# Reading z chunks straight from the accumulator in a Mamba-2 and mixture-of-experts layer

## The diff under test

A z chunk is no longer copied, halved, from its bank into `cv`. ScalarE's tanh reads the bank, with the factor one half as its scale, and VectorE's product in `store` reads the bank too, without the factor, so that `zs` holds twice its value before; `finish` multiplies by 0.5 in the product of scan and gate, which becomes a scalar_tensor_tensor. The bank of a z chunk is free when its product is done (`s_prod`) and no longer after the copy (`s_drain`); `s_drain` now counts only the six chunks with a convolution. TensorE's wait moves into `bank_free`.

```diff
             def tanh_of(g, n):
-                act.wait_ge(s_drain, NCH * g + (n + 1))
+                if CHUNKS[n][0] == "z":
+                    act.wait_ge(s_win, NCH * g + (n + 2))
+                    act.activation(th[:, n % 2, :], banks[(n + 1) % 2][:, 0:L], ACT.Tanh, scale=0.5).then_inc(s_th, 1)
+                    return
+                act.wait_ge(s_drain, NCONV * g + (CONV_AT[n] + 1))
...
-                dve.scalar_tensor_tensor(dst, src, 1.0, cv[:, n % 2, 0:w], ALU.add, ALU.mult).then_inc(s_prod, 1)
+                value = banks[(n + 1) % 2][:, 0:w] if kind == "z" else cv[:, n % 2, 0:w]
+                dve.scalar_tensor_tensor(dst, src, 1.0, value, ALU.add, ALU.mult).then_inc(s_prod, 1)
...
-                dve.tensor_tensor(ybuf[:, c % 2, :], ybuf[:, c % 2, :], zs[:, c, :], ALU.mult).then_inc(s_fin2, 1)
+                dve.scalar_tensor_tensor(ybuf[:, c % 2, :], ybuf[:, c % 2, :], 0.5, zs[:, c, :], ALU.mult, ALU.mult).then_inc(s_fin2, 1)
...
-                if kind == "z":
-                    dve.wait_ge(s_win, NCH * g + (n + 2))
-                    dve.wait_ge(s_prod, NCH * g + (n - 1))
-                    dve.tensor_scalar(cv[:, slot, 0:L], bank[:, 0:L], 0.5, None, ALU.mult).then_inc(s_drain, 1)
-                    return
...
                     if w and n == 4:
-                        drain(g, 4)
                         conv_lo(g, 6)
                         if ssd:
                             weights(s, 1)
...
-                    if w and n != 4 and not (isinstance(g, int) and g == 0 and n == 0):
+                    if w and n in CONV_AT and not (isinstance(g, int) and g == 0 and n == 0):
                         drain(g, n)
...
+            def bank_free(g, n):
+
+                before = (n - 2) % NCH
+                if CHUNKS[before][0] == "z":
+                    pe.wait_ge(s_prod, NCH * g + (before + 1))
+                else:
+                    pe.wait_ge(s_drain, NCONV * g + (CONV_AT[before] + (1 if n >= 2 else 1 - NCONV)))
...
-                            pe.wait_ge(s_drain, NCH * g + (n - 1))
+                            bank_free(g, n)
```

More of the change, by code:

```diff
@@ L1694, in out_tile @@
                 if q == 0:
-                    pe.wait_ge((s_drain, s_a2r, s_stev, s_fin1)[nb], (NCH * GROUPS, 1, GROUPS, IC)[nb])
+                    pe.wait_ge((s_drain, s_a2r, s_stev, s_fin1)[nb], (NCONV * GROUPS, 1, GROUPS, IC)[nb])
                 if q == 0 and nb == 1:
```

## The computation

```python
def project(h):
    z, xbc, dt = jnp.split(h @ w_in, [...], axis=-1)
    xbc = jax.nn.silu(centred_dwconv(xbc, conv_w, conv_b))
    xs, bm, cm = jnp.split(xbc, [...], axis=-1)
    dt = jax.nn.softplus(dt + dt_bias)
    return z, xs, bm, cm, dt
...
def finish(y, z):
    y = y.reshape(b, l, SSM_D_INNER)
    return rms_norm(y * jax.nn.silu(z), norm_g) @ w_out
```

## Baseline

| | before |
|---|---|
| time, median of 3 runs | 2176.81 us (2176.36 to 2181.66) |
| profiled execution, its own time | 2174.73 us |
| its span in the profile | 2173.2 us |
| TensorE matmuls (PE) busy | 1974.7 us, 91% |
| VectorE (DVE) busy | 1229.5 us, 57% |
| ScalarE (ACT) busy | 498.0 us, 23% |
| mean granted TensorE clock | 0.96 |

### Profiler output for the unedited kernel

One profiled execution on the slowest core, in us unless ns is written; L12 is line 12 of the kernel. 1 busy time (PEld: TensorE's weight loads), 2 busy tenths in 40 slices (PEclk: granted clock), 3 DMA queues, 4 the chain that ended last, 5 costly groups with the idle time before them and its releaser, 6 DMA issues.

```text
span 2173.2 us, 27626 instructions
## 1 busy us (share of the span) xinstructions
PE 1974.7 (91%) x10090; PEld 1222.7 (56%) x10090; DVE 1229.5 (57%) x1999; ACT 498.0 (23%) x577; POOL 153.9 (7%) x214
## 2 busy tenths in 40 slices
PE   5778999999999999989988899888989889999888
PEld 2368887878888887867877533333333333333332
DVE  2457898888888888887875533133323223332224
ACT  3232434333333342434444200000000000000000
POOL 0000010100000000000881000000000000000000
PEclk9789999999999999999999999999999999999999
DMA  9958676767676767678754699999999999999996
GB/s 354 319 163 265 182 234 174 239 177 240 181 224 202 216 195 229 196 229 284 268 181 161 272 426 425 427 425 426 428 426 426 427 425 427 428 426 426 427 425 268
DMA packets 294718, 666.68 MB, mean 307 GB/s; under 512 B 13505, under 2 KB 188001, under 8 KB 261009
## 3 DMA queue, kind: packets, MB, share of 16 engines
q1 hardware_dynamic: 285728, 639.45, 78.7%
q0 software_dynamic: 7984, 26.40, 3.6%
q10 hardware_dynamic: 960, 0.23, 0.1%
HBM read 655.40 MB, written 10.65 MB: 306 GB/s over the span
## 4 chain that ended last, share of the span: by engine, by line
DMA 29%; PE 17%; POOL 4%; DVE 1%; issue 1%; SPq 1%; ACT 0%; DVEq 0%; POOLq 0%
DMA wt<-in_moe_w_up 29%; PE bank L1849 12%; PE bank L1706 2%; POOL ysq L640 1%; POOL ysq L647 1%; POOL ysq L645 1%; PE bank L1874 1%; SPq L531 1%; PE bank L1813 0%; PE bank L1814 0%; PE bank L1831 0%; PE bank L1765 0%; PE bank L1758 0%; PE bank L1806 0%; DVE x L1483 0%
## 5 line engine op out<-in xcount | busy, mean ns | idle before, releaser
L1849 PE MATMUL bank<-wt,xe 128*64 128x512 f32 x1984 | 468.0, 627 | 82.3 <-DMA wt<-in_moe_w_up 82.3
L1483 DVE TENSOR_TENSOR x<-x,bank 128x512 f32<-128x512 f32 x256 | 158.5, 682 | 538.1 <-PE bank L1831 538.1
L1603 PE MATMUL bank<-hTh,whi 128*128 128x256 f32 (+1 forms) x1264 | 413.7, 347 | 8.5 <-ACT whi L708 5.9
L1604 PE MATMUL bank<-hTl,whi 128*128 128x256 f32 (+1 forms) x1264 | 407.2, 342 | 0.0
L1849 PEld LDWEIGHTS bank<-wt,xe 128*64 128x64 f32 x1984 | 164.8, 144 | 382.5 <-issue 382.5
L1603 PEld LDWEIGHTS bank<-hTh,whi 128*128 128x128 f32 x1264 | 245.8, 194 | 37.7 <-issue 6.1
L1604 PEld LDWEIGHTS bank<-hTl,whi 128*128 128x128 f32 x1264 | 245.9, 195 | 25.5
L1608 PE MATMUL bank<-hTh,wlo 128*128 128x256 f32 (+1 forms) x1264 | 231.2, 335 | 0.2 <-DVE wlo L959 0.2
L1874 PE MATMUL bank<-wt,hdn 128*64 128x512 f32 x1024 | 226.8, 595 | 1.4 <-DVE hdn L1495 1.4
L871 ACT ACTIVATE gsb<-bank 128x512 f32<-128x512 f32 x32 | 19.1, 597 | 838.0 <-PE bank L1849 838.0
L1608 PEld LDWEIGHTS bank<-hTh,wlo 128*128 128x128 f32 x1264 | 196.8, 190 | 24.7 <-DVE wlo L959 0.4
(11 more groups left out here) (304 smaller groups left out, 1836.0 us busy)
## 6 DMA issues: line engine op xcount, KB each, us to landing
wt<-in_moe_w_gate SPq DMA_DIRECT2D x64, 2048.0 KB, 16.6
wt<-in_moe_w_up SPq DMA_DIRECT2D x64, 2048.0 KB, 21.1
wt<-in_moe_w_down SPq DMA_DIRECT2D x64, 2048.0 KB, 18.5
raw<-in_ssm_w_in SPq DMA_DIRECT2D x80, 1024.0 KB, 5.8
raw<-in_ada_w SPq DMA_DIRECT2D x70, 1024.0 KB, 6.1
raw<-in_ssm_w_out SPq DMA_DIRECT2D x32, 1024.0 KB, 5.1
fr<-in_ada_w SPq DMA_DIRECT2D x26, 1024.0 KB, 11.3
bc<-cum_d POOLq DMA_DIRECT2D x32, 512.0 KB, 5.3
```

The source lines that it names most:

```text
L1483: dve.tensor_tensor(x1[:, tt, cols], x1[:, tt, cols], banks[(1, 3, 6, 7)[nb]][:, :], ALU.add).then_inc(s_acc2, 1)
L1603: pe.matmul(bank[:, 0:width], wh[:, k, :], hTh[:, k, 0:width], start=(k == 0), stop=False)
L1604: last = pe.matmul(bank[:, 0:width], wh[:, k, :], hTl[:, k, 0:width], start=False, stop=False)
L1849: last = pe.matmul(banks[0][SLOTS * h:SLOTS * h + SLOTS, :], rows[:, k, :], wt[2 * q + h][:, FF * i:FF * i + FF], start=(k == 0), stop=(k ...
```

## Timing with the edit

The edit cost 4.7% of the run time.

The changed kernel takes 2280.53 us (2278.68 to 2282.06) against 2177.1 us before: 1.047 times as long, 95% interval 1.0456 to 1.0483, so 103 us slower. (2177.1 us is the median with a fourth run added to the three known before; 2176.8 us was the prediction's base.)

A forecast was written before the change was run, and what follows sets the result against it. TensorE was taken to set the pace, with VectorE behind it in fixed order, so new TensorE waits move the end. Sum: 2176.8 + 82 + 3 + 12 = 2274 us, rounded; range 2252 to 2298 us.

The forecast's parts named there:

- The long stall: At projection 5, TensorE waits for the first z chunk's product: 11.7 us in each of seven groups, 82 us.
- The short wait for the third z chunk: The projection after projection 7 waits for the third z chunk's product: about 1.7 us, 12 us in seven groups.
- little comes back: VectorE loses 32 copies but was waiting elsewhere, and TensorE does not win the stall back; no gain in the sum.
- Group 0: The group without a scan beside the projection: only a split and the product there, about 2.7 us.
- The prediction's rival: VectorE's later work shifts, each group makes up the stall, only saved copies count: 2175 us; faster 0.03, same 0.04.
- The clock: After longer pauses TensorE's granted clock may fall for some microseconds: up to 15 us left above the sum.
- The saved copies: VectorE loses 32 copies, 0.33 us each from start to start where shown, but it was waiting elsewhere.

## Afterwards

### Why the prediction was right

**The main cause.** TensorE waits for the product of the first z chunk. That product now frees the bank that projection 5 wants, and it has its turn on VectorE behind two finishes, the differences, two splits of weights and the decay weights. In the changed kernel TensorE stood still there for 84.5 us in seven groups, out of 103 us lost. This was shown from both sides. With TensorE's wait alone moved from the copies to the products in the kernel before, all copies kept, the time was 2287.8 us against 2180.6 us, a ratio of 1.048, as large as the 1.047 of the whole change. With the copies left out and that one product, with its tanh, moved up to where the bank is wanted, it was 2187.5 us, a ratio of 1.003.

**The long stall, sized from one group: right.** The prediction took the end of the product in the timeline before, less the two copies ahead of it, minus the start of projection 5: 11.7 us in each of seven groups, 82 us. The trace after has 11.3 to 12.8 us, 84.5 us in all. It works because VectorE was busy without a gap up to the product, so that its clock time did not depend on TensorE. With 5.5 us of VectorE's work moved behind the product, the kernel took 2252.1 us, a ratio of 1.033 in place of 1.047.

**The short wait for the third z chunk: right as a wait, worth nothing in the time.** The prediction took the product's end, 628.38 us, less the end of projection 7 at about 625.4 us and 1 us of small work, and wrote 1.7 us, 12 us in seven groups. By its own terms this is 2.0 us. The waits measured 1.65 us each, 11.6 us in all, and TensorE started projection 8 later by 2.00 us per group. As the paragraph on "little comes back" shows, these 2 us came back at the group's end.

**Group 0: mis-sized.** Group 0 has no scan beside it, and the prediction counted one split of weights and the product there, 2.7 us. Group 0 waited 7.3 us and grew by 9.5 us. The missing term is a transfer: the product, and the tanh before it, stand behind the split of the weights of projection 6, and these had not landed. The trace before had it to read: projection 5 of group 0 began at 182.81 us, and the product ended at 190.54 us, 7.7 us later. ScalarE and then VectorE in group 0 of the changed kernel:

```profile
186.09 1.91 ACT L708 ACTIVATE whi<-raw 128x2048 fp32r<-128x2048 f32 x1 [5.61 <-DMA raw<-in_ssm_w_in]
```

```profile
188.03 2.29 DVE L963 TENSOR_TENSOR wlo<-raw,whi 128x2048 fp32r<-128x2048 f32 x1 [4.70 <-ACT whi L708]
190.24 0.41 DVE L1007 SCALAR_TENSOR_TENSOR zs<-th,bank 128x256 f32<-128x256 f32 x1
```

**"Little comes back": wrong by 13.8 us.** The long stalls are not won back, as forecast, but the wait on the modulation rows at a group's end fell from 23.3 to 9.5 us. There TensorE waits for sums on VectorE that stand behind the split of the next group's first weights, and these are late. VectorE, the kernel before and then the changed one, from the split of projection 9's weights to the next split:

```profile
526.03 2.28 DVE L959 TENSOR_TENSOR wlo<-raw,whi 128x2048 fp32r<-128x2048 f32 x1
...
540.08 2.29 DVE L959 TENSOR_TENSOR wlo<-raw,whi 128x2048 fp32r<-128x2048 f32 x1 [2.38 <-ACT whi L708]
```

```profile
696.11 2.28 DVE L963 TENSOR_TENSOR wlo<-raw,whi 128x2048 fp32r<-128x2048 f32 x1
...
710.20 2.29 DVE L963 TENSOR_TENSOR wlo<-raw,whi 128x2048 fp32r<-128x2048 f32 x1 [0.22 <-ACT whi L708]
```

The first split frees the buffer, and the weights for the second land about 9.8 us later in both kernels (528.3 to 538.1 us, 698.4 to 708.3 us, where ScalarE takes them up). VectorE comes to that first split shortly after the product of the third z chunk. What moved is TensorE: held back for that product at projection 8, it comes to the group's end later in relation to the transfer, by about as much as it was held (2.00 us at projection 8, 1.98 us less behind projection 9). So the short wait of projection 8 costs next to nothing. Two kernels show it, both without the copies and with the first z chunk's product moved up: with the third one's moved up too, the waits at projection 8 were gone, and the wait on the modulation rows was 22.9 us in place of 11.0 us. The prediction's rival, a stall made up within each group, thus came true for the short waits alone.

**The clock: held only as room above, in fact part of the sum.** The prediction left up to 15 us above its sum for a lower clock. Behind a 12 us stall the 512-wide matmuls start 0.43 us apart instead of 0.23. The changed kernel in two windows, behind the product and then from where the matmuls are fast again (busy times, then the granted clock, DMA share, GB/s):

```profile
658.97:665.10 6.13, 6.13 (x15) 4.80 (x16) 3.37 (x6) 0.00 (x0) 0.00 (x0) 0.50 0.19 52
665.10:671.00 5.90, 5.90 (x27) 4.87 (x26) 0.00 (x0) 0.00 (x0) 0.00 (x0) 1.00 0.46 124
```

The granted clock is 0.50 of 2.4 GHz, that is 1.2 GHz, and then 1.00. It adds 2.17 us per group behind the long stall. Over the 5 to 6 us behind each of the seven long stalls the mean granted clock was 0.50 to 0.72, and behind each of the seven short waits of 1.6 to 1.7 us it was 1.00. The wait on the modulation rows had done the same before, and 0.92 us per group of that came back as it shrank. The Trainium skill, "TensorE: Matmul & The Clock Gate", section "HAM oscillation — how this bites in real kernels", describes waits between groups of matmuls that put the clock back to half each time; this trace agrees for the long stalls, with the 0.50 to 0.72 above, and shows no such fall behind the short ones.

**The sum.** Product waits 103.4 us, less 13.8 us given back, leaves 89.6 us. The clock adds 7.9 us net in seven groups (2.17 - 0.92 - 0.12 us each) and about 2 us in group 0, the rest of its 9.5 us. About 4 us are pauses at the waits beyond what the waits' row counts (12.31 against 12.07 us, 2.00 against 1.65 us), 103.6 us in all. The prediction of 2274 us left the refund out of its sum, 13.8 us too much, and the clock, group 0's transfer and the pauses beside the waits, 9.9, 4.6 and about 4 us too little. These largely cancel, and it is in part luck that the sum came within 7 us of 2280.5 us. The long stall, four fifths of the loss, was no luck.

**The saved copies.** They were expected to bring little, and no run shows a gain from them: the best variant without copies was still slower than the kernel before (1.0012 to 1.0041 times as long). It also had 23.0 us of product waits that the kernel before has not, so what the copies are worth alone was not isolated. Nor do the instructions take longer for reading in place: the product took 0.410 us from the bank and 0.417 us from `cv`, the tanh 0.374 and 0.404 us (medians of 32 and 40). The Trainium skill, "VectorE: DVE Perf Modes", section "Why PSUM operands drop a tier", says that an operand in PSUM limits VectorE's faster modes and leaves float32 at the basic rate; this product of two float32 tensors shows no price, in agreement with it (0.410 and 0.417 us).

### What to carry to other kernels

A copy out of the accumulator is also a release of its bank: before taking one out, find the new last reader, and read from the timeline when its engine will come to it and when the bank is wanted next; the difference is the stall, in every round of the loop. If the copy is to go, move its last reader up first, and look in the trace for what else stands ahead of it, transfers among them. A short wait in front of a later, longer one can be free, as the one of projection 8 was here, so taking it away need not gain anything.

### What the runs showed of the hardware

- TensorE's clock can make a pause cost more than its length. In the kernel with both products moved up, pauses of 2.9 to 3.6 us at the ends of seven groups were each followed by a stretch at a lower granted clock (0.50 to 0.71 over the next 5 to 6 us), and the `whi` matmuls of the next projection took 8.80 to 10.08 us in the six groups that have one. With one product moved up, pauses of 1.2 to 2.2 us left four of six such projections at a granted clock of 1.00 and 7.35 to 7.40 us; the two others (0.69 and 0.71) took 9.0 us. The total of the two kinds of waits was the same within 1.1 us (34.0 and 32.9 us), and the times differed by 9 us.
- The length of a pause alone does not tell whether the clock falls. In the kernel with one product moved up it fell behind pauses of 2.19 and 1.26 us and stayed at 1.00 behind one of 1.99 us. What decides it was not tested.
- What the lower clock cost behind long stalls hardly followed their length: behind stalls of 12.1 us the `whi` matmuls of projection 5 took 9.54 us on average, behind stalls of 7.5 us 9.29 us, and 7.37 us without a stall.
